# The last eight blocks of the modulation product are computed in the combine stage instead of the scan stage

## The diff under test

The whole work on blocks 4 to 11 goes from the scan stage to the combine stage, where it uses the class that the first stage already uses, with a PSUM bank of its own. Blocks 4 to 8 are multiplied ahead of the combine stage's transposes, blocks 9 to 11 behind its RMS sums. ScalarE copies four results ahead of its square root, the fifth behind it, and the last three between the shifts of `hT`.

```diff
@@ combine_phase
+        ada = Modulation(s, d["w_ada_2"], range(ADA_FIRST, ADA_ALL), s.ps("ada_bank", [P, ADA_COLS]), s.ps("ada_turn", [P, 8 * DC]),
+                         silu_c, late, b_ada, two, silu_made)
...
@@ vector, at its end
+            ada.add(v)
...
@@ sync
             sp.dma_start(xT[:, :, SEQ:], d["ctxT"].rearrange("(c p) t -> p c t", p=P)).then_inc(ctx_loaded, 16)
+            sp.dma_start(cs[:, 0], d["c_2"]).then_inc(late_loaded, 16)
+            sp.dma_start(cs[:, 1], d["c_ctx_2"]).then_inc(late_loaded, 16)
+            sp.dma_start(b_ada[:], d["b_ada_2"][:, 2 * DC:]).then_inc(late_loaded, 16)
+            for i in range(ADA_ALL - ADA_FIRST):
+                ada.load(sp, i)
             sp.wait_ge(taken, DC)
             sp.dma_start(d["x2T"], xT[:, :, 0:SEQ]).then_inc(stored, 16)
...
+            sp.wait_ge(ada.added, 1)
+            sp.dma_start(d["mod"][:, 2 * DC:], late[:]).then_inc(late_stored, 16)
+            sp.wait_ge(late_stored, 16)
@@ tensor
-            pe.wait_ge(made, 4)
+
+            for i in range(5):
+                ada.multiply(pe, i)
+            pe.wait_ge(made, 6)
             pe.wait_ge(dve, at["normed"])
...
+            for i in range(5, ADA_ALL - ADA_FIRST):
+                ada.multiply(pe, i)
+            ada.turn_all(pe)
@@ scalar
+            act.wait_ge(late_loaded, 48)
+            act.activation(silu_c[:], cs[:].rearrange("p q c -> p c q"), ACT.Silu).then_inc(silu_made, 1)
+            for i in range(4):
+                ada.take(act, i)
             act.wait_ge(dve, at["var"])
             act.activation(rstd[:], rstd[:], ACT.Sqrt).then_inc(rooted, 1)
+            ada.take(act, 4)
...
+                if c % 3 == 1:
+                    ada.take(act, 5 + c // 3)
@@ scan_phase: the same work is taken out
-            load_ada(0)
...
-                if 0 < p + 1 < LATE:
-                    load_ada(p + 1)
...
-            act.wait_ge(late_loaded, 48)
-            act.activation(silu_c[:], cs[:].rearrange("p q c -> p c q"), ACT.Silu).then_inc(silu_made, 1)
...
-                if head(p):
-                    take_ada(p)
...
-                pe.wait_ge(ada_taken, h + 1)
...
-                    modulate(p, 0)
...
-                    modulate(p, 1)
...
-            for n in range(4 * DC):
-                i, j = divmod(n, ADA_COLS // P)
-                last = pe.transpose(ada_sums[:, n], ada_rows[:, i, j * P:(j + 1) * P], two[0:2, :])
-            last.then_inc(ada_turned, 1)
```

More of the change, by code:

```diff
@@ L1283, in combine_phase @@
         mod = s.sb("mod", [P, 2 * DC, 2])
-        eps = s.sb("eps", [P, 1])
+        late = s.sb("late_mod", [P, 4 * DC, 2])
+        b_ada = s.sb("b_ada", [P, 4 * DC])
+        cs, silu_c = s.sb("cs", [P, 2, DC]), s.sb("silu_c", [P, DC, 2])
+        two, eps = s.sb("two", [P, 2]), s.sb("eps", [P, 1])
         w1 = s.sb("w1", [P, DC])
@@ L1293, in combine_phase @@
             "made", "dve_steps", "rooted", "swapped", "taken", "squared", "stored"))
-        scaled, shifted = s.sem("scaled"), s.sem("shifted")
+        late_loaded, silu_made, scaled, shifted, late_stored = (s.sem(n) for n in ("late_loaded", "silu_made", "scaled", "shifted", "late_stored"))
+        ada = Modulation(s, d["w_ada_2"], range(ADA_FIRST, ADA_ALL), s.ps("ada_bank", [P, ADA_COLS]), s.ps("ada_turn", [P, 8 * DC]),
+                         silu_c, late, b_ada, two, silu_made)
         block = s.block()
@@ L1352, in _ @@
             pool.memset(ones[:], 1.0).then_inc(made, 1)
+            pool.memset(two[:], 0.0).then_inc(made, 1)
             pool.memset(eps[:], RMS_EPS).then_inc(made, 1)
-            pool.wait_ge(made, 3)
+            pool.wait_ge(made, 4)
+            pool.affine_select(out=two[:], in_=two[:], compare_op=ALU.not_equal, fill=1.0, base=0,
+                               pattern=[[-1, 2]], channel_multiplier=1).then_inc(made, 1)
             pool.affine_select(out=ident[:], in_=ident[:], compare_op=ALU.not_equal, fill=1.0, base=0,
@@ L1375, in _ @@
                 pe.matmul(sumc[:], ones[:], sq[:, c % 2, SEQ:], start=c == 0, stop=c == DC - 1).then_inc(swapped, 1)
+            for i in range(5, ADA_ALL - ADA_FIRST):
+                ada.multiply(pe, i)
+            ada.turn_all(pe)
         @block.scalar
         def _(act):
+            act.wait_ge(late_loaded, 48)
+            act.activation(silu_c[:], cs[:].rearrange("p q c -> p c q"), ACT.Silu).then_inc(silu_made, 1)
+            for i in range(4):
+                ada.take(act, i)
             act.wait_ge(dve, at["var"])
             act.activation(rstd[:], rstd[:], ACT.Sqrt).then_inc(rooted, 1)
+            ada.take(act, 4)
             act.wait_ge(ctx_loaded, 16)
-            act.wait_ge(made, 4)
+            act.wait_ge(made, 6)
             for c in range(DC):
@@ L2316, in scan_phase @@
         zeros = s.sb("zeros", [P, 4, DENSE])
[L2317 to L2323, removed]
         gates_cleared = s.sem("gates_cleared")
@@ L2327, in scan_phase @@
         ptb, ob, ssb = s.ps("scores", [P, 4, P]), s.ps("out", [P, SEQ]), s.ps("sumsq", [P, SEQ])
-        ada_sums = ssb[:, 0:8 * DC].rearrange("p (n q) -> p n q", q=2)
-        LATE = ADA_ALL - ADA_FIRST
         loaded = {n: s.sem(f"{n}_loaded") for n in ("f0", "f1", "i", "q", "g")}
@@ L2369, in load_gate @@
                 sp.dma_start(gz[:], d["zT"][h + Z_GB, :, 0:SEQ]).then_inc(loaded["g"], 16)
-            def load_ada(i):
-                need(sp, ada_products, i - 1)
-                sp.dma_start(w_ada[i % 2][:], d["w_ada_2"][ADA_FIRST + i]).then_inc(w_ada_loaded[i % 2], 16)
             load_f(0)
@@ L2377, in _ @@
             load_gate(0)
-            sp.dma_start(cs[:, 0], d["c_2"]).then_inc(late_loaded, 16)
-            sp.dma_start(cs[:, 1], d["c_ctx_2"]).then_inc(late_loaded, 16)
-            sp.dma_start(b_ada[:], d["b_ada_2"][:, 2 * DC:]).then_inc(late_loaded, 16)
-            load_ada(0)
             for p in PERIODS:
@@ L2388, in _ @@
                     load_qi(p + 2)
-                if 0 < p + 1 < LATE:
-                    load_ada(p + 1)
                 if head(p) and p:
                     load_gate(p)
-            sp.wait_ge(late_made, 1)
-            sp.dma_start(d["mod"][:, 2 * DC:], late[:]).then_inc(late_stored, 16)
-            sp.wait_ge(late_stored, 16)
             sp.wait_ge(stored, 16 * HEADS)
@@ L2404, in _ @@
                 pool.memset(mask[r][:], 1.0).then_inc(made, 1)
[L2405 to L2408, removed]
             pool.memset(eps[:], RMS_EPS).then_inc(made, 1)
@@ L2501, in log_out @@
                 AN.mark("lno", h, act.activation(inv[:], ssb[:], ACT.Ln, scale=DK_SCALE ** 2, bias=eps[:]))
-            def take_ada(i):
-                act.wait_ge(ada_products, i + 1)
-                act.activation(ada_rows[:, i], ob[0:2, :], ACT.Copy).then_inc(ada_taken, 1)
             for p in PERIODS:
@@ L2627, in _ @@
                     sums(p)
-            pe.wait_ge(two_made, 2)
-            pe.wait_ge(ada_taken, LATE)
-            AN.after(pe, "lno", HEADS - 1)
-            for n in range(4 * DC):
-                i, j = divmod(n, ADA_COLS // P)
-                last = pe.transpose(ada_sums[:, n], ada_rows[:, i, j * P:(j + 1) * P], two[0:2, :])
-            last.then_inc(ada_turned, 1)
         @block.vector
@@ L2735, in _ @@
                     sums_of_logs(p + 1, 1)
-            ve.wait_ge(late_loaded, 48)
-            ve.wait_ge(ada_turned, 1)
-            ve.tensor_tensor(late[:], ada_sums, b_ada[:].unsqueeze(2).to_broadcast([P, 4 * DC, 2]), ALU.add).then_inc(late_made, 1)
 G1, SH2, SC2, G2 = 2 * DC, 3 * DC, 4 * DC, 5 * DC
```

## What the kernel has to compute

```python
mod = jax.nn.silu(c) @ w_ada[l] + b_ada[l]
mod_c = jax.nn.silu(c_ctx) @ w_ada[l] + b_ada[l]
sh1, sc1, g1, sh2, sc2, g2 = jnp.split(mod[:, None, :], 6, axis=-1)
sh1c, sc1c, g1c, sh2c, sc2c, g2c = jnp.split(mod_c, 6, axis=-1)
h = _modulate(_rmsnorm(x, norm1_w[l]), sh1, sc1)        # combine stage: needs sh1, sc1
hc = _modulate(_rmsnorm(xc, norm1_w[l]), sh1c, sc1c)
mix, mix_c = _token_mixers(h, hc, ...)                  # input, delta and scan stages
x = x + g1 * mix                                        # merge stage: needs g1
x = x + g2 * _peer(_modulate(_rmsnorm(x, norm2_w[l]), sh2, sc2), ...)
```

## Where the time went without the edit

| | before |
|---|---|
| median of 3 runs (lowest, highest) | 4754.51 us (4744.5, 4769.63) |
| the profiled execution, its span | 4769.63 us, 4767.9 us |
| busy: PE, DVE, ACT, POOL | 89%, 67%, 42%, 19% |
| combine stage: its first DMA issue, the first of the stage behind it | 1595.65 us, 1675.85 us |
| scan stage: first and last issue of a `w_ada` block | 2935.5 us, 3166.5 us |
| scan stage: `w_ada` block from issue to landing, median, longest | 10.2 us, 24.2 us (7.6 us at the least, the first stage's with them) |
| scan stage: one head, 3093.52 to 3127.68 us: PE, DVE, ACT busy, granted clock | 34.16 us: 30.34, 23.54, 19.86 us, 0.75 |
| combine stage, 1595 to 1611 us: granted clock, moved by DMA | 0.50, 327 GB/s |
| combine stage, 1611 to 1642 us: granted clock, moved by DMA | 0.50, 205 GB/s |

### Its profile

The page is one execution under the profiler, slowest core; times in us unless marked ns, Lnnn a source line. Parts: engine busy times, 40 slices in busy tenths (PEclk is TensorE's granted clock), DMA queues, the critical chain, the costliest instruction groups (busy, mean ns, idle before and its releaser), DMA issues. The chain is left out here.

```text
span 4767.9 us, 60084 instructions
## 1 busy us (share of the span) xinstructions
PE 4249.3 (89%) x22088; PEld 3553.0 (75%) x22088; DVE 3214.5 (67%) x4503; ACT 2000.6 (42%) x2351; POOL 922.6 (19%) x820
## 2 busy tenths in 40 slices
PE   8987999999999389999688886888898888879998
PEld 3346777777777278878588785557688788879998
DVE  6127988898888532233388885664489974579997
ACT  1115777677676211111356654554333332223333
POOL 1010000000000100000000002000067777745552
PEclk9988999999999789999799998778899999989999
DMA  9348999999999433244301104625244367799996
GB/s 365 117 156 341 369 368 364 368 367 368 369 363 367 165 129 111 103 133 143 97 29 40 41 12 164 234 94 195 100 137 130 115 223 251 252 357 409 408 405 249
DMA packets 291795, 1073.49 MB, mean 225 GB/s; under 512 B 45732, under 2 KB 98548, under 8 KB 237780
## 3 DMA queue, kind: packets, MB, share of 16 engines
q1 hardware_dynamic: 228916, 860.83, 48.9%
q0 software_dynamic: 62688, 210.11, 11.8%
HBM read 915.19 MB, written 155.60 MB: 225 GB/s over the span
## 5 line engine op out<-in xcount | busy, mean ns | idle before, releaser
L1171 DVE TENSOR_TENSOR moe_low<-moe_raw,moe_high 128x2048 fp32r<-128x2048 f32 x256 | 574.5, 2286 | 56.0 <-ACT moe_high L1079 53.0
L84 PE MATMUL peer_bank<-kept_t_high,peer_high 128*128 128x384 f32 (+1 forms) x1152 | 412.6, 358 | 97.9 <-DVE peer_low L3056 97.5
L1079 ACT ACTIVATE moe_high<-moe_raw 128x2048 fp32r<-128x2048 f32 x256 | 478.3, 1906 | 3.3 <-DMA moe_raw<-w_gate_up 1.7
L3369 ACT ACTIVATE peer_high<-peer_raw 128x1024 fp32r<-128x1024 f32 x272 | 287.5, 1057 | 368.2 <-DMA peer_raw<-expert_v 277.3
L3291 POOL DMA_INDIRECT gate_matrix<-peer_whole_gate,peer_cell x336 | 401.9, 1196 | 119.4 <-issue 106.5
L86 PE MATMUL peer_bank<-kept_t_high,peer_low 128*128 128x384 f32 (+1 forms) x1152 | 404.0, 351 | 0.0
L85 PE MATMUL peer_bank<-kept_t_low,peer_high 128*128 128x384 f32 (+1 forms) x1152 | 403.8, 351 | 0.0
L84 PE MATMUL peer_bank<-peer_hidden_high,peer_high 128*128 128x384 f32 x1024 | 344.1, 336 | 28.0 <-DVE peer_hidden_low L3166 28.0
L3056 DVE TENSOR_TENSOR peer_low<-peer_raw,peer_high 128x1024 fp32r<-128x1024 f32 x272 | 331.8, 1220 | 40.9 <-ACT peer_high L3369 40.2
L86 PE MATMUL peer_bank<-peer_hidden_high,peer_low 128*128 128x384 f32 x1024 | 343.6, 336 | 0.0
L85 PE MATMUL peer_bank<-peer_hidden_low,peer_high 128*128 128x384 f32 x1024 | 343.6, 336 | 0.0
(11 more groups left out here) (585 smaller groups left out, 10472.0 us busy)
## 6 DMA issues: line engine op xcount, KB each, us to landing
moe_raw<-w_gate_up SPq DMA_DIRECT2D x256, 1024.0 KB, 6.9
moe_raw<-w_down SPq DMA_DIRECT2D x128, 1024.0 KB, 7.2
peer_raw<-expert_u SPq DMA_DIRECT2D x128, 512.0 KB, 3.8
peer_raw<-expert_v SPq DMA_DIRECT2D x128, 512.0 KB, 10.4
rows<-mix_zero POOLq DMA_DIRECT2D x12, 2048.0 KB
zin_only_w<-w_in SPq DMA_DIRECT2D x48, 512.0 KB, 3.8
gate_matrix<-gla_zeros POOLq DMA_DIRECT2D x32, 768.0 KB, 41.7
hidden<-peer_gelu SPq DMA_DIRECT2D x128, 192.0 KB, 2.0
```

What stands on the lines that cost most here:

```text
L84: pe.matmul(out, wh, xh, start=start, stop=False)
L1079: act.activation(high[:, gu_slot[j]], raw[:, gu_slot[j]], ACT.Copy).then_inc(gu_high, 1)
L1171: v.tensor_tensor(low[:, slot], raw[:, slot], high[:, slot].bitcast(F32), ALU.subtract).then_inc(gu_low, 1)
L3369: act.activation(high[:, k % 4], raw[:, k % 4], ACT.Copy).then_inc(cut_high, 1)
```

## A guess before measuring

TensorE was taken as the scan stage's limit, 30.3 of a head's 34.2 us. Scan 28 us less and combine 37 us more made net 9 us more: 4762 us, range 4738 to 4785.

## Measured

The edit cost 0.75% of the run time.

The kernel after takes 4793.7 us (median of 4 runs, 4790.36 to 4796.17), the kernel before 4758.79 us (4 runs, 4744.5 to 4769.63). The ratio is 1.0075, 95% interval 1.0046 to 1.0104: 0.75% slower, clear of noise, where 4762 us in a range of 4738 to 4785 us and a change within half a per cent were forecast.

The account below looks back on a forecast made before the run.

Parts of the forecast that it names:

- The early part: Combine stage: first block at about 1622 us, then one every 8 to 9 us; fifth product, ahead of transposes, 22 us later.
- The end of the stage: Combine stage: three blocks, turns, addition and store take about 31 us behind the RMS sums instead of 16, 15 us more.
- The scan stage: Scan stage: shorter heads and an earlier start sum to 28 us less, range 20 to 38.
- The price of the lower clock: Scan stage: a head shrinks at most 3.4 us, 1 to 2 us if transposes and updates run at the lower clock.
- the start of the stage: Scan stage: its start gives back about 5 us.
- head two: Scan stage: the second head, which also waited for weights, gives back about 8 us.
- head three: Scan stage: the third head, which also waited for weights, gives back about 4.5 us.
- the later five with the end: Scan stage: the remaining heads and the stage's end give back 10.5 us in all, at 1 to 2 us a head.
- The sum: Whole program: combine 37 us more and scan 28 us less, net 9 us more, within half a per cent.

## Review

### Why the prediction was wrong

**The main cause of the loss is the combine stage, 45 us longer (80.3 to 125.5 us), and that was forecast at 37.** The main cause of the miss is the scan stage: of the 28 us less that were forecast for it, the traces show 6.5 to 14. The forecast was 9 us more for the program, and it was 35 to 39. With the products in both stages the program took 4804.43 us, 50 us more than before (ratio 1.0116, 1.0095 to 1.0136), and the combine stage 123.9 us. With one chunk of eight multiplied in the kernel after, the stage took 102.2 us in one trace: about half of the 45 us is serial TensorE time, the other half is waiting for loads, copies and the last store. The order of the instructions turns both into stage time: ScalarE's square root stood behind four copies of products, VectorE waited 28.76 us for it, and the transposes stood behind five blocks. The five blocks ended last: the normalised rows were ready at 1677.9 us, the transposes began at 1680.14, when the fifth product was done. To put the square root ahead of the copies would by itself not have brought them forward in this trace. No run tried another order, such as fewer blocks ahead of the transposes.

**The early part: right in kind, 10 us too small.** The forecast was a first block 26 us into the stage, one more every 8 to 9 us, and transposes 22 us later than before. The pace was nearly right (7.03 us of matmuls and 0.77 us of waiting for the copy, 7.8 us). The start was not: the first product began 37.8 us into the stage, the transposes 78.9 us instead of 46.8, 32 us more. The step that failed took weights and gathers as streams that share the DMA engines and forgot that they had no room: they were busy at a share of 0.99 and 378 GB/s until the first product began, 37.7 us, and in a stretch as long of the stage before at 0.81 and 307 GB/s. The difference is room for about 2.7 MB (an estimate from these rates), and the change issued two blocks of 2 MB into it. A tiny load of `c` stood 8.40 us in the issuing queue, and the 2 MB blocks were issued only at 14.9 us. With these loads put first, the first product began at 10.4 us, but VectorE's rows came 16 us later, and the program took 4791.6 us against 4793.7. The Trainium skill, DMA: Bandwidth & Descriptors, section Queues, rings and completion order, has two statements on this: a DMA engine consumes one queue's descriptors in the order of the ring, and goes round between the queues that have work. The trace agrees with the first: the loads of `c` and `c_ctx` landed 18.5 to 25.5 us after their issue behind the large ones, and ScalarE had all three by 1.9 us after the last one's issue when they stood ahead. With the second it fits that the gathers, which have another queue, came in time meanwhile: VectorE waited 1.29 us for one of them.

**The end of the stage: right.** 15 us more were forecast for three blocks, turns, addition and store behind the RMS sums; it was 14.4 us (15.9 to 30.3).

**The scan stage: a gain of 28 us was forecast, 14 us came in the pair of traces first compared, 6.5 us against a second traced execution of before, and 0 or 11 us over more runs.** With the products left out of both stages the program took 4754.62 us against 4754.33 (ratio 1.0004, 0.9994 to 1.0013). But the kernel after took 10.7 us less than the kernel with the products in both stages, which has the same combine stage (4793.7 against 4804.43 us, no run of one within the range of the other). Neither is 28 us. Two steps failed:

- *The price of the lower clock.* The forecast let a head shrink by at most 3.4 us, by 1 to 2 us if transposes and updates ran at the lower clock, and its sum of 28 us takes about 2.1 us for each of the five later heads. The loop was as forecast: without the product TensorE waits for VectorE's keys (2.08 us), and the scan of logarithms still waits for ScalarE. But the granted clock of the stage fell from 0.72 to 0.57, near its lower level (0.50, which is 1.2 GHz). Within one head the transposes took 1.54 us instead of 0.87, twice, the scores 1.07 instead of 0.65, the updates 4.11 instead of 2.36. On the path this gave back 3.05 us (from the first key transpose to the next sum of squares 29.76 us instead of 26.71) of 3.28 us saved ahead of it. A head went from 34.15 to 33.92 us, so the term of 1 to 2 us a head was 0.2. The products that looked like load had kept TensorE at its upper clock for the work behind them. The rule that fits is in the Trainium skill, TensorE: Matmul & The Clock Gate, section What's actually happening: the engine is throttled by default, and activity releases it. The trace agrees in that direction; what made the clock fall in the outputs it doesn't tell: in the trace of before it was 0.50 from 3118 to 3130 us, while TensorE was busy 10.96 us of 12. Filler matmuls in the scan stage of after raised the stage's clock to 0.75 and shortened the second half of the outputs from 5.4 to 3.1 us. The program took 4794.74 us, no less: in most heads the fillers held up the outputs themselves. In two heads they held up nothing, and these took 31.3 and 31.2 us instead of 33.9. So a head whose second half of the outputs runs at the upper clock is about 2.6 us shorter, where leaving out the products made it 0.2 us shorter.
- *One trace taken for the stage's time.* The same scan code took 307.9, 300.6 and 297.1 us in three executions, with heads, the fourth to the seventh, of 31.5 to 34.2 us; the three heads of 31.5 us are two in which the clock stayed up through the second half of the outputs (1.90 us for sixteen matmuls instead of 3.51) and the one behind one of them, whose first half product took 3.60 us instead of 5.51. In 13 more runs of the kernel before, the mean granted clock of the whole run was 0.945 in the two fastest (4740.05 and 4746.19 us) and 0.941 to 0.942 in the six slowest (4755.02 to 4757.4), which fits. Without the products the scan stage took 293.6 to 294.1 us in four traces. The forecast drew its sum from the longest. Of the single terms, the start of the stage gave 5.35 us (5 forecast), head two 6.0 (8), head three 1.2 (4.5), the later five with the end 1.3 in all (10.5).

**The sum.** 37 less 28 gave 9 us more, which is 4763.5 us on a start of 4754.51; the forecast's 4762 is 1.5 us less, for no reason given. It was 45 less 6 to 14, which against the second trace of before is 38.6 us of a difference of 35.5. The stages ahead of combine, the same in all the kernels, took 1594.3 to 1602.1 us in the traces, and peer 1356.4 to 1366.2, so a few microseconds of any pair of traces are not the change's.

**What stays open.** The costs don't add up to the microsecond: products in both stages cost 50 us, in neither nothing, yet the move cost 39 us against the same 4754.33 us (35 against its own runs of before). So the gain from the scan stage depended on which combine stage stood ahead, 0 or 11 us, and why is not known; the traces of the scan stage differ less (293.6 to 294.1 us without products, 297.1 with them behind the new combine stage). The scan stage in the fastest executions of before was not traced. What decides when the clock falls in the outputs was not isolated. The split of the 45 us rests on one trace of the kernel with one chunk of eight.

### What to carry to other kernels

An engine's idle time is room for moved work only while its loads have room too and nothing that sets the stage's end stands behind that work in any engine's order; here 59 us of matmuls (9.94 us for the first block, 7.03 for each of the other seven) went into a stage with full DMA engines and a gap of 9 us between the first block's arrival (37.8 us into the stage) and the old start of the transposes (46.8), and the stage became 45 us longer. Work taken from an engine that is near its limit by busy time may give back little or nothing if that work keeps its clock up: price the rest at the lower clock before counting the gain. And take a stage's time from more than one execution when its clock lies between the two levels.

### What the runs showed of the hardware

The scan stage's time varies by 11 us for the same instructions (297.1 to 307.9 us), with the granted clock at 0.75 to 0.72; without the products it varies by 0.5 us, at 0.55 to 0.58. Sixteen output matmuls of 64 columns take 1.90 us at the upper clock and 3.51 at the lower, six transposes 0.87 and 1.54. A load of one vector of 1024 numbers stood 8.40 us in the issuing queue behind larger ones, and 0.42 us where it stood ahead of them. In the first stage TensorE waited 3.3 us for a weight load in the first trace of before, 8.1 us in the second and 7.9 us in that of after, most of the 5.5 us by which the time ahead of combine differs; why is open.
